# The running sums over the second modulation's weight slabs, moved from VectorE to GpSimd as a product and a sum

## The diff under test

VectorE's fused multiply-add over each half slab is taken out of `between`. GpSimd runs the same sums behind its rope table in iterations 8 to 19: a product in place in the slab's buffer, then an addition into the running sum, with a semaphore between the two. The first half of the first two vectors needs only the product.

```diff
@@ pool_program
+            def accumulate(q):
+                b = _slab_buffer(q)
+                pool.wait_ge(d_stage[b], 16 * _slab_loads(q))
+                pool.wait_ge(s_fold, 8)
+                v, kk = divmod(q - 16, 4)
+                dst = (stage[2][:, 0:1024], stage[2][:, 1024:2048], g2_bc[:])[v]
+                for i in range(2):
+                    k = 2 * kk + i
+                    src = stage[b][:, i * 1024:(i + 1) * 1024]
+                    if k == 0 and v < 2:
+                        e.tensor_scalar(dst, src, sil[:, 0, 0:1], None, ALU.mult).then_inc(s_acc, 1)
+                    else:
+                        e.tensor_scalar(src, src, sil[:, k, 0:1], None, ALU.mult).then_inc(s_prod, 1)
+                        if v == 2:
+                            pool.wait_ge(d_g2, 16)
+                        pool.wait_ge(s_acc, 2 * (q - 16) + i)
+                        pool.wait_ge(s_prod, 2 * (q - 16) + i + 1 - min(v + 1, 2))
+                        e.tensor_tensor(dst, src, dst, ALU.add).then_inc(s_acc, 1)
+
             rope_gain(0)
             for it in range(LAST):
                 if it + 1 < NX:
                     rope_gain(it + 1)
+                if 8 <= it < 20:
+                    accumulate(it + 8)
@@ dve_program
-            def accumulate(q):
-                ...
-                for i in range(2):
-                    k = 2 * kk + i
-                    src = stage[b][:, i * 1024:(i + 1) * 1024]
-                    if k == 0 and v == 2:
-                        dve.wait_ge(d_g2, 16)
-                        e.scalar_tensor_tensor(dst, src, sil[:, 0, 0:1], dst, ALU.mult, ALU.add).then_inc(s_acc, 1)
-                    elif k == 0:
-                        e.tensor_scalar(dst, src, sil[:, 0, 0:1], None, ALU.mult).then_inc(s_acc, 1)
-                    else:
-                        dve.wait_ge(s_acc, 2 * (q - 16) + i)
-                        e.scalar_tensor_tensor(dst, src, sil[:, k, 0:1], dst, ALU.mult, ALU.add).then_inc(s_acc, 1)
...
@@ between(it)
                 yield
                 if it >= NX:
                     x2_norm(NORM2[it][0])
-                if 8 <= it < 20:
-                    accumulate(it + 8)
                 yield
```

More of the change, by code:

```diff
@@ L460, in build @@
         s_xn2, s_xn2T, s_hid, s_y1, s_y = sem("s_xn2"), sem("s_xn2T"), sem("s_hid"), sem("s_y1"), sem("s_y")
-        s_vone, s_rg = sem("s_vone"), sem("s_rg")
+        s_vone, s_rg, s_prod = sem("s_vone"), sem("s_rg"), sem("s_prod")
         NB = NT // 4
```

## What the kernel has to compute

```python
mod = (silu(c) @ w_mod + b_mod)[:, None, :]
sh1, sc1, g1, sh2, sc2, g2 = split(mod, 6, axis=-1)      # D = 1024 each
h = modulate(rms_norm(x, norm1_g), sh1, sc1)
q_a, k_a, v_a, q_b, k_b, v_b = in_proj(h, w_in)          # context rows likewise
...                                                      # head norms, rope on A
o_a = window_attention(q_a, k_a, v_a, ctx, sink)         # 128-wide blocks
o_b = neighbourhood_attention(q_b, k_b, v_b, ctx, bias)
x = x + g1 * (concat(rms_norm(o_a, on_a), rms_norm(o_b, on_b)) @ w_out)
h2 = modulate(rms_norm(x, norm2_g), sh2, sc2)
x = x + g2 * (silu(h2 @ w_gate) * (h2 @ w_up)) @ w_down
```

## Baseline

| | |
|---|---|
| time, median of three | 1819.87 us |
| profiled execution: its time beside its span | not timed apart: the page gives the span, 1814.2 us |
| span of the eight cores | 1806.2 to 1814.2 us |
| busy PE / VectorE / ScalarE / GpSimd | 1684.2 / 895.1 / 826.0 / 57.9 us |
| chain of waits, by engine | PE 62%, VectorE 13%, ScalarE 12%, issue 7%, DMA 6% |

### One profiled run, no edit

The page is one execution under the profiler, slowest core; times in us unless marked ns, Lnnn a source line. Parts: engine busy times, 40 slices in busy tenths (PEclk is TensorE's granted clock), DMA queues, the critical chain, the costliest instruction groups (busy, mean ns, idle before and its releaser), DMA issues.

```text
span 1814.2 us, 30985 instructions; the slowest of 8 cores (1806.2 to 1814.2 us)
## 1 busy us (share of the span) xinstructions
PE 1684.2 (93%) x12346; PEld 828.1 (46%) x12346; DVE 895.1 (49%) x1531; ACT 826.0 (46%) x1402; POOL 57.9 (3%) x70
## 2 busy tenths in 40 slices
PE   5888999999999999987699999999999999999998
PEld 2444444455544444444344444444444444444444
DVE  1376888889787777775232222232222322323222
ACT  2567888887778788876320220302203022030110
POOL 0200000000000000010100000000000000000000
PEclk9998999999999999998899999999999999999999
DMA  9963333332254121179751203112031120220101
GB/s 276 298 173 104 104 109 123 120 120 97 69 114 95 64 74 63 61 141 169 142 119 59 93 12 116 42 64 93 13 113 45 56 93 20 103 55 30 70 0 70
DMA packets 86080, 171.53 MB, mean 95 GB/s; under 512 B 30769, under 2 KB 47793, under 8 KB 85938
## 3 DMA queue, kind: packets, MB, share of 16 engines
q1 hardware_dynamic: 69106, 149.82, 25.6%
q0 software_dynamic: 16832, 19.73, 8.0%
HBM read 149.40 MB, written 33.55 MB: 101 GB/s over the span
## 4 chain that ended last, share of the span: by engine, by line
PE 62%; DVE 13%; ACT 12%; issue 7%; DMA 6%; DVEq 0%; SPq 0%; ACTq 0%
PE p_po L1005 17%; PE p_pss L977 16%; PE p_pss L983 16%; ACT t_P L1217 5%; PE p_fb L770 3%; PE p_fb L815 3%; DMA t_stage<-w_mod 2%; DVE t_ms L1277 2%; DVE t_P L1316 2%; PE p_pss L724 2%; DMA xs_scratch<-t_xres 2%; ACT t_junk L1020 1%; PE p_po L922 1%; ACT t_sq L1068 1%; DVE t_xnT L1251 1%
## 5 line engine op out<-in xcount | busy, mean ns | idle before, releaser
L1217 ACT ACTIVATE t_P<-p_pss 128x1024 bf16<-128x1024 f32 x378 | 377.4, 1016 | 117.2 <-PE p_pss L895 59.7
L1230 ACT ACTIVATE t_sg<-p_pss 128x512 f32<-128x512 f32 x176 | 105.1, 597 | 693.2 <-PE p_pss L977 679.8
L977 PE MATMUL p_pss<-t_xn2T,t_wg 128*128 128x512 bf16 x1408 | 334.3, 380 | 14.3 <-ACT t_sg L1230 14.3
L1569 DVE TENSOR_TENSOR t_actT<-p_pss,t_sg 128x512 bf16<-128x512 f32 x176 | 121.6, 691 | 457.4 <-PE p_pss L983 377.2
L983 PE MATMUL p_pss<-t_xn2T,t_wu 128*128 128x512 bf16 x1408 | 333.3, 380 | 0.0
L1005 PE MATMUL p_po<-t_wd,t_actT 128*128 128x512 bf16 x1408 | 305.2, 379 | 0.0
L770 PE MATMUL p_fb<-t_w_in_bf,t_xnT 128*128 128x512 bf16 (+1 forms) x1168 | 266.4, 363 | 0.1
L977 PEld LDWEIGHTS p_pss<-t_xn2T,t_wg 128*128 128x128 bf16 x1408 | 137.7, 98 | 180.5 <-ACT t_sg L1230 14.8
L983 PEld LDWEIGHTS p_pss<-t_xn2T,t_wu 128*128 128x128 bf16 x1408 | 138.0, 98 | 166.9 <-issue 1.4
L1005 PEld LDWEIGHTS p_po<-t_wd,t_actT 128*128 128x128 bf16 x1408 | 137.8, 98 | 166.1
L1583 DVE TENSOR_TENSOR t_tmp<-p_po,t_g_bc 128x512 f32<-128x512 f32 x64 | 44.2, 691 | 219.0 <-PE p_po L1005 219.0
(11 more groups left out here) (159 smaller groups left out, 1445.9 us busy)
## 6 DMA issues: line engine op xcount, KB each, us to landing
t_stage<-w_mod SPq DMA_DIRECT2D x24, 1024.0 KB, 10.1
t_xt<-x SPq DMA_DIRECT2D x32, 512.0 KB, 4.2
t_xres<-x SPq DMA_DIRECT2D x32, 512.0 KB, 3.9
xs_scratch<-t_xres SPq DMA_DIRECT2D x32, 512.0 KB, 3.5
t_xin<-xs_scratch SPq DMA_DIRECT2D x32, 512.0 KB, 5.6
t_xrs<-xs_scratch SPq DMA_DIRECT2D x32, 512.0 KB, 4.4
out<-t_xrs SPq DMA_DIRECT2D x32, 512.0 KB, 2.8
t_wf<-w_in SPq DMA_DIRECT2D x8, 640.0 KB, 16.6
```

What stands on the lines that cost most here:

```text
L977: mm = e.matmul(pg[J % 2], wg[g][:, k, jj * 128:(jj + 1) * 128], xn2T[blk % 2][:, k, :], start=(k == 0), stop=(k == 7))
L1217: act.on(e.activation(P[:, G % RP, :], pss[G % 2][:], AF.Exp), s_S, G + 1).then_inc(s_P, 1)
L1230: act.on(e.activation(sg[:], pg[J % 2], AF.Silu), s_pg, J + 1).then_inc(s_sg, 1)
L1569: dve.on(e.tensor_tensor(actT[:, j, :], pu[J % 2], sg[:], ALU.mult), s_pu, J + 1).then_inc(s_hid, 1)
```

## A guess before measuring

The prediction took no single engine as the limit: the chain of waits passes through PE, ScalarE and VectorE in short pieces. Its sum was 1820 - 3 + 5 = 1822 us, 8 times in 10 between 1810 and 1848.

## On the chip

Change in run time: +1.4%.

The kernel with the change takes 1844.51 us (median; 1842.17 to 1844.69), against 1819.11 us before: the ratio is 1.0145, with an interval of 1.013 to 1.016. It is 25.4 us slower, inside the range that was given and 22.5 us over the time that was predicted.

A forecast was written before the change was run, and what follows sets the result against it.

The forecast's parts named there:

- the term that decided it: Iterations 8 to 19: the 5 us added in the sum for VectorE's loss of speed while GpSimd also works in SBUF.
- What the removed work is worth: VectorE, iterations 8 to 19: the 31 us taken off are nearly all slack, 0 to 5 us back.
- GpSimd's own work: GpSimd, iterations 8 to 19: products and additions take 9 to 12 us in an iteration of 23.4, and it keeps up.
- What the contention costs: VectorE beside GpSimd in SBUF: operations stretch by a quarter over 11 us, 2.7 us an iteration, as much as it lost.
- The mechanism: VectorE and GpSimd in SBUF: the rope table's 716 to 1679 ns suggested that the two may disturb each other.
- The way to the other side: Iterations 8 to 19: GpSimd holds VectorE some 6 us an iteration against 2.6 removed, 1862 us; slower by over 2%: 0.14.

## Looking back

### Why the prediction was right in its range and off in its middle

The kernel became 25.4 us slower (1844.51 against 1819.11 us). I had predicted 1822 us, between 1810 and 1848; the time lies inside by the width of the range, since the term that decided it was off fivefold. The main cause: three kinds of VectorE operations (the bias multiply of the attention weights, the head scaling and the merge scaling), started while GpSimd adds a slab, wait until that addition of 2.4 us is over. On the mean core VectorE's operations became 25 us longer in the twelve iterations (27.7 us above their own time, where it was 2.8), and 22 us of such stretch lie in additions, 3 us in products. With only the second operand of the additions taken away, and GpSimd busier (146 us over the slabs in place of 131), the kernel took 1823.73 us, where the kernel before took 1817.78 us on the same chip.

**What the removed work is worth: right.** I had read from equally long iterations with and without the sums that the work taken off VectorE was nearly all slack, 0 to 5 us back. (I had put it at 31 us; it is 29.7, as two of the 24 operations are plain products of 0.745 us.) With the sums taken from both engines the kernel took 1816.93 us, a ratio of 1.0003 (0.9982 to 1.0025). The 30 us became VectorE's wait for ScalarE ahead of the mask multiply, 49.2 us in place of 20.1 on core 0.

**GpSimd's own work: right.** I had estimated 9 to 12 us in an iteration and that it keeps up. It took 131 us in twelve iterations, 10.9 us each. The product was dearer than thought (2.8 to 3.8 us on the slowest core, estimated 1.5 to 3) and the addition cheaper (2.3 to 2.8 us, estimated 3). No slab's load was late enough to matter: with products in place of the additions the buffers come free later still, and most of the loss was gone.

**What the contention costs: the step that failed.** I took VectorE's operations to stretch by a quarter over GpSimd's 11 us, 2.7 us an iteration, and called that "as much as it lost: no change"; the sum then held 5 us for it. The stretch was about that size, 25 us in twelve iterations, 2.1 us each. What was wrong was the netting. The step before had just found that time taken off VectorE there is worth nothing; a stretch elsewhere in the iteration can't be paid with it. The removed sums stood ahead of a wait for ScalarE. The holds fall mostly on bias multiplies and merge scalings that stand ahead of the head scaling in VectorE's order, and ScalarE's next copy waits for the head scaling: 15.3 us on core 0 from 190 to 460 us, where in the kernel before it waited for it not at all. There nearly all of it counts: 25 us of stretch, 25.4 us of time. The term of the sum was 5 us and measured 25.

**The mechanism** was only half seen. The rope table's spread in the trace before said that the two engines disturb each other, and I took it for a slowdown in proportion. It is a wait for the end of one instruction: a head scaling that starts 0.05 us behind an addition takes 4.05 us in place of 1.88. VectorE's own rows before held the sign: bias multiplies with a median of 681 ns and a maximum of 1235. In the kernel before 110 of them, on eight cores, took over 1 us, and each ended 0.55 us after a rope table's multiplication on GpSimd, the same wait for its end. The Trainium skill, on its page SBUF — State Buffer, section Who interferes with whom, says that a VectorE instruction with two inputs in SBUF contends with a GpSimd instruction that reads SBUF, that one in a two-port mode contends with GpSimd too, and that the second to issue blocks until the first is done. For the additions the trace agrees: the residual, with one input in PSUM, was held in none of 72 starts, and the head scaling in all of 11.

**The way to the other side** that I gave, holds for most of GpSimd's length, some 6 us an iteration and 1862 us, was right in kind and too large: GpSimd's products, over half of its time, account for only 3 us of the stretch. With the additions alone, and no products, the kernel still took 1835.3 us.

**What stays open:** why a product lets VectorE go long before its end, 1.74 us before it in every held case, where an addition holds to its end. Also how much of the last few us is placement: the additions alone fell 7.9 us short of the full loss, of which the products' own 3 us explain a part; the rest may go with other meetings in time, which no run fixed.

### What to carry to other kernels

Don't net work taken off an engine against delay added to it: price each at its own place in the iteration, by what waits for it there. Before elementwise work goes to GpSimd beside a busy VectorE, count VectorE's operations whose inputs lie in SBUF, and not only those that others wait for: each can be held for the rest of a GpSimd addition, and a hold delays what stands behind it in VectorE's order. If the work has to be there, cut the additions: four of 256 columns in place of one of 1024 cost 6.6 us in place of 25.4, though GpSimd's own additions became 40% longer.

### What the runs showed of the hardware

- A hold lasts for the rest of the GpSimd addition in progress. Bias multiplies that started in its first 0.25 us took 2.16 us above their own 0.68 (median of 9); those from 2.0 us on took nothing more (7).
- A GpSimd product of the same 128x1024 f32 holds in its first part only. The 38 bias multiplies and 39 merge scalings that products held ended as if let go 1.74 us before the product's end, and took at most 0.83 and 0.26 us above their own time; no bias multiply that started over 1.25 us into a product was held. The page of the Trainium skill named above has the later one wait for the whole instruction; for the product the measurement differs, and it decides. The head scaling was held in none of 52 starts; 39 of these came 1.53 us before the product's end, behind that point, and the other 13 are those of the next item.
- The wait goes the other way too. The products' own times come in steps: of 192 on eight cores 69 took 2.85 us, 78 about 3.3, 29 took 3.8 and 13 took 4.75 us. At the start of each of the 78 a bias multiply was under way for another 0.56 to 0.67 us, and the 29 had a second one right behind it. At the start of each of the 13 a merge scaling was under way and a head scaling followed at 0.22 us: it kept its 1.88 us, and the product took 1.90 us more than the shortest. At the start of 68 of the 69 none of the three was under way. This is read from the trace; no run changed it alone.
- GpSimd's product of one slab half (2.84 us at the shortest) is longer than its addition of two (2.35 us).
